# Rotary step of a hybrid decoder: rotation by TensorE against half-swapped copies made by SBUF transfers

## The chip, the cores and the metric

One core of a Trainium2 chip runs the whole program in one launch. The metric is the device time of that launch in microseconds (us), the median of three runs. Engines are named as in the profile: PE (TensorE matmul), PEld (its weight loads), DVE (VectorE), ACT (ScalarE), POOL (GpSimd), and SP (SyncE, which issues most transfers).

## The reference, cut to what matters

Two layers, each with three groups of heads (mLSTM, RWKV-7, sparse attention), for 512 prompt tokens and 8 x 8 sample tokens, T = 576 in all. The sparse attention needs its queries and two of its keys with a rotary position code, on heads of 64:

```
def rope(x, pos):
    half = HEAD_DIM // 2
    inv = ROPE_THETA ** (-jnp.arange(half, dtype=jnp.float32) / half)
    ang = pos.astype(jnp.float32)[:, None] * inv[None, :]
    cos = jnp.cos(ang)[None, :, None, :]
    sin = jnp.sin(ang)[None, :, None, :]
    x1 = x[..., :half].astype(jnp.float32)
    x2 = x[..., half:].astype(jnp.float32)
    return jnp.concatenate([x1 * cos - x2 * sin, x2 * cos + x1 * sin], -1).astype(x.dtype)
...
        q_rot = rope(q_raw, pos)
        kv4 = jnp.stack([kv4[:, :, 0], kv4[:, :, 1], rope(kv4[:, :, 2], pos), kv4[:, :, 3]], 2)
        wkv = jnp.stack([rope(wkv[:, :, 0], pos), wkv[:, :, 1]], 2)
```

In the kernel's layout (channels on the partitions, tokens along a row) that is six tiles of 128 x 576 per layer: four of queries, one selection key, one window key. Beside it the same stage computes the compressed keys and values: a hidden product over 16 positions of two heads (`cmp_w1`), SiLU, and a small second product (`cmp_w2`).

## The kernel before, in words

Each engine has its own program, written out by hand, layer after layer; semaphores join them. `Chain` makes an engine wait for its own last instruction before the next one. Per layer the order is: input projection, mLSTM, RWKV, then the stage of the compressed keys (`cmp_pe`, `cmp_act`, `cmp_dve`), attention of the prompt, attention of the samples, output product, feed-forward.

Ahead of the compressed-key stage stands a barrier called "half": PE, DVE, ACT and POOL each report arrival (`iteration_ends`), SP waits for all four, clears the shared semaphores and lets them go (`clear`). Its tail on PE is `hidden_values_pe`: hidden products of the values (line 1198), sums of the samples (line 1317), transposes of the normed heads (line 1517). DVE meanwhile norms the RWKV heads (`head_norm_step`, lines 1476 to 1488), updates the sample states (lines 1464 and 1465) and writes the heads' outputs (lines 1498 to 1502). POOL has nothing to do between the clearing of the mLSTM buffers and the barrier. The last RWKV product of the layer (`rw_y_pe`, line 1297) is the last reader of the buffer `KR` in `x_buf`.

In the stage itself a rotated tile is made from a product with a signed permutation matrix (`rot`) on PE into two PSUM banks (`rope_pe`, through the helper at line 512), then by DVE: the product with the sine table from PSUM (line 1593), the product with the cosine table (line 1594), the sum (line 1595). PE takes two tiles at a time, with a hidden product of the keys (`hidden_pe(0, g)`, 16 products of 128 x 296, line 1198) behind the first and the second pair. Then it waits for all six sums, transposes the two values into rows (line 1544), waits for ACT to copy them out (lines 1575 and 1576), turns the sample gates (line 1549), and waits for DVE (gates, hidden sums: lines 1219 to 1223 and 1601) and ACT (SiLU, line 1585) before the second small products (lines 1556 to 1561). DVE copies those out, and a meeting of PE, ACT and DVE ends the stage.

SP issues, behind the barrier, two loads of the residual into `x_buf`, the second weights (`cw2`), and after the six sums the two stores of keys and values.

## Time and profile before

| | |
|---|---|
| median of three runs | 2818.67 us (2816.88 to 2821.94) |
| profiled execution, its span from first to last instruction | 2815.0 us; the page lists no other time for it, and the median stands 3.67 us above the span |
| instructions in the span | 39825 |
| PE busy | 2466.2 us, 88% |
| DVE busy | 1711.8 us, 61% |
| ACT busy | 1127.9 us, 40% |
| POOL busy | 365.5 us, 13% |
| chain that ended last | PE 79%, DVE 11%, ACT 4%, the rest 6% |

The page gives shares of the whole span, over stages that have different limits. The stage of the change lies, per layer, between the first instruction behind the barrier and the meeting: 47.2 us in layer 0 (473.4 to 520.6) and about the same in layer 1 (from 1652.6). What happens there is read from the timeline of each engine in that stretch.

### The profile page before, as it was taken

To read this page: it belongs to the slowest core of one execution; us is meant where nothing else is said; L and a number is where in the kernel's file an instruction comes from. 1 tells how busy PE (TensorE), PEld (TensorE's weight loads), DVE (VectorE), ACT (ScalarE), POOL (GpSimd) and SP (SyncE) were. 2 spreads that over 40 slices of the span, in tenths; PEclk is the share of its full clock that TensorE was granted. 3 is DMA by queue.
4 is the path that set the end of the run, shared out by engine and by line. 5 is a ranking of instruction groups with operands and counts; after the bars stand their busy time and mean duration, and the time that the engine had idled before them with its cause. 6 is when DMAs were issued, how large, how long until landed. Compare 5 with 4: busy or idle time off the path is not lost.

```text
span 2815.0 us, 39825 instructions
## 1 busy us (share of the span) xinstructions
PE 2466.2 (88%) x15802; PEld 2095.7 (74%) x15802; DVE 1711.8 (61%) x2018; ACT 1127.9 (40%) x1370; POOL 365.5 (13%) x160
## 2 busy tenths in 40 slices
PE   5997788688999999889968977978699999999993
PEld 5996686434999999879957853358588888888883
DVE  6853765424544044188347555153599898989895
ACT  4441000353422122144420015432476777777773
POOL 2330000000334344233300000011100000000001
PEclk9997898696999999989969886959799999999997
DMA  4210311300222352122112113010999999999993
GB/s 151 79 62 16 129 53 52 121 25 24 88 82 95 115 158 96 64 68 87 62 42 87 53 77 114 7 38 31 379 420 393 375 387 375 385 384 384 382 371 114
DMA packets 115995, 452.28 MB, mean 161 GB/s; under 512 B 12834, under 2 KB 47522, under 8 KB 86370
## 3 DMA queue, kind: packets, MB, share of 16 engines
q1 hardware_dynamic: 110882, 431.92, 41.8%
q0 software_dynamic: 2624, 9.44, 1.0%
q10 hardware_dynamic: 2304, 8.39, 0.7%
q8 instruction: 125, 2.05, 0.3%
q14 instruction: 60, 0.49, 0.1%
HBM read 415.00 MB, written 42.95 MB: 163 GB/s over the span
## 4 chain that ended last, share of the span: by engine, by line
PE 79%; DVE 11%; ACT 4%; issue 2%; DMA 2%; POOL 1%; another core or an unknown queue 1%; SPq 0%; DVEq 0%; ACTq 0%; POOLq 0%; PEldq 0%
PE ps_buf L512 31%; PE ps_buf L2376 12%; PE ps_buf L2380 6%; PE ps_buf L2407 6%; PE ps_buf L1163 3%; PE ps_buf L2413 3%; PE ps_buf L1198 2%; ACT arena L1737 2%; PE ps_buf L1653 2%; PE ps_buf L1687 1%; PE ps_buf L1151 1%; PE ps_buf L2391 1%; PE ps_buf L1840 1%; PE ps_buf L1642 1%
## 5 line engine op out<-in xcount | busy, mean ns | idle before, releaser
L512 PE MATMUL ps_buf<-xh_buf,whl_buf 128*128 128x288 f32 x3392 | 612.4, 301 | 38.0 <-DVEq L165 34.1
L2498 DVE TENSOR_TENSOR ring_lo<-ring,high_buf 128x2048 fp32r<-128x2048 f32 (+2 forms) x288 | 594.5, 2108 | 53.1 <-ACT high_buf L2454 50.6
L2454 ACT CAST high_buf<-ring 128x2048 fp32r<-128x2048 f32 (+2 forms) x288 | 503.2, 1764 | 128.6 <-PE ps_buf L2380 70.5
L512 PEld LDWEIGHTS ps_buf<-xh_buf,whl_buf 128*128 128x128 f32 x3392 | 507.3, 191 | 49.6 <-issue 30.3
L500 POOL TENSOR_TENSOR whl_buf<-arena,whl_buf 128x1024 fp32r<-128x1024 f32 (+1 forms) x114 | 299.2, 2624 | 561.2 <-ACTq L165 560.5
L512 PE MATMUL ps_buf<-xl_buf,whl_buf 128*128 128x288 f32 x1696 | 368.3, 299 | 0.0
L497 ACT CAST whl_buf<-arena 128x1024 fp32r<-128x1024 f32 (+1 forms) x114 | 124.8, 1094 | 478.8 <-PE ps_buf L512 466.7
L2376 PE MATMUL ps_buf<-high_buf,xbh_buf 128*128 128x512 f32 (+1 forms) x768 | 290.0, 378 | 5.2 <-ACT high_buf L2454 5.2
L2376 PE MATMUL ps_buf<-high_buf,xbl_buf 128*128 128x512 f32 (+1 forms) x768 | 288.3, 375 | 0.0
L512 PEld LDWEIGHTS ps_buf<-xl_buf,whl_buf 128*128 128x128 f32 x1696 | 275.4, 191 | 0.0
L2380 PE MATMUL ps_buf<-ring_lo,xbh_buf 128*128 128x512 f32 (+1 forms) x768 | 197.0, 378 | 0.1
L2407 PE MATMUL ps_buf<-high_buf,ht_buf 128*128 128x512 f32 x704 | 181.2, 397 | 0.0
L500 POOL TENSOR_TENSOR whl_buf<-cols_buf,whl_buf 128x1024 fp32r<-128x1024 f32 x16 | 39.7, 2483 | 1004.6 <-ACTq L165 1004.3
L2376 PEld LDWEIGHTS ps_buf<-high_buf,xbh_buf 128*128 128x128 f32 x768 | 144.9, 189 | 28.5 <-issue 5.6
L2376 PEld LDWEIGHTS ps_buf<-high_buf,xbl_buf 128*128 128x128 f32 x768 | 144.9, 189 | 23.0
L2380 PEld LDWEIGHTS ps_buf<-ring_lo,xbh_buf 128*128 128x128 f32 x768 | 141.0, 188 | 25.2 <-DVE ring_lo L2498 3.6
L2407 PEld LDWEIGHTS ps_buf<-high_buf,ht_buf 128*128 128x128 f32 x704 | 129.8, 188 | 28.5
L512 PE MATMUL ps_buf<-hh_buf,whl_buf 128*128 128x288 f32 x704 | 123.0, 296 | 0.0
L2302 POOL DMA_INDIRECT yg_buf<-d_ys,slot_buf x10 | 9.4, 937 | 806.6 <-DMA d_ys<-yb_buf 791.0
L512 PEld LDWEIGHTS ps_buf<-hh_buf,whl_buf 128*128 128x128 f32 x704 | 103.5, 188 | 0.0
L2413 PE MATMUL ps_buf<-ring_lo,ht_buf 128*128 128x512 f32 x352 | 97.7, 396 | 0.0
L1642 PE MATMUL ps_buf<-cols_buf 64*128 64x128 f32 (+3 forms) x256 | 64.7, 591 | 27.9 <-ACTq L165 27.9
(536 smaller groups left out, 3536.5 us busy)
## 6 DMA issues: line engine op xcount, KB each, us to landing
ring<-d_moe_up SPq DMA_DIRECT2D x128, 1024.0 KB, 7.3
ring<-d_moe_dn SPq DMA_DIRECT2D x80, 1024.0 KB, 7.3
ring<-d_moe_up SPq DMA_DIRECT2D x64, 768.0 KB, 6.5
arena<-d_w_in SPq DMA_DIRECT2D x54, 512.0 KB, 3.6
arena<-d_w SPq DMA_DIRECT2D x44, 512.0 KB, 3.7
arena<-d_w SPq DMA_DIRECT2D x16, 704.0 KB, 4.0
arena<-d_pages_c SPq DMA_DIRECT2D x64, 128.0 KB, 2.0
cols_buf<-d_w_out SPq DMA_DIRECT2D x16, 512.0 KB, 3.7
```

Of the source, the lines that this page charges most:

```text
L497: a(nc.scalar.copy(part(slot, 0, nk, size), src), *sig)
L500: g(nc.gpsimd.tensor_tensor(part(slot, 1, nk, size), src, part(slot, 0, nk, size).bitcast(F32), ALU.subtract), *sig)
L512: last = nc.tensor.matmul(ps_buf[0:rows, b + a_, 0:HALF], w, m[:, a_ * HALF:(a_ + 1) * HALF], start=start, stop=stop)
L1163: last = pe.matmul(ps_buf[0:n, 3 * s_ + b, c], l_[0:n, c], r_[0:n, c], start=True, stop=True)
L1198: last = nc.tensor.matmul(bank(4 * j + 2 * g + half, 9 * 32 + 8), cw1[j][:, 8 * half + p_, :], ckb[:, :, j, g, 8 * p_:8 * p_ + 8], start=p ...
L1642: pe.matmul(bank(b + g, n), qrot[lo:lo + 64, h, t0:t0 + P], cols[lo:lo + 64, keys(w), 0:n], start=True, stop=False)
L2376: pe.matmul(ps_buf[:, o + w, 0:n], x_[:, b % 2, 4 * q + k, :], high_part(u)[:, n * k:n * k + n], start=q == 0 and k == 0 and i == 0, stop= ...
L2380: last = pe.matmul(ps_buf[:, o + w, 0:n], XBH[:, b % 2, 4 * q + k, :], low_part(u)[:, n * k:n * k + n], start=False, stop=q == 1 and k == 3)
L2407: pe.matmul(ps_buf[:, 6 + h, 0:512], t_[:, f, :], high_part(u)[:, c], start=f == 0 and i == 0, stop=False)
L2413: last = pe.matmul(ps_buf[:, 6 + h, 0:512], HTH[:, f, :], low_part(u)[:, c], start=False, stop=f == FC - 1)
L2454: ac.copy(high_part(n), ring[:, 2048 * slot:2048 * slot + unit_cols(n % BLOCK_UNITS)])\
L2498: ve.tensor_tensor(low_part(n), ring[:, at:at + unit_cols(n % BLOCK_UNITS)], high_part(n).bitcast(F32), ALU.subtract).then_inc(S("moe_lo"), 1)
```

## The change

The sine table gets its sign in the rows of the first half of each head, and the permutation matrix goes. For the four queries SP copies, ahead of the barrier, each 32-partition half of a head to the place of the other half in the free part of `x_buf` (`swq`; four transfers of 32 x 2304 numbers, once the last RWKV product is done), and POOL multiplies the copies by the signed sine, in place, before it reports to the barrier. For the two keys the same is done behind the barrier (`swk` in the arena, four transfers of 32 x 2 x 576, two POOL products). DVE is left with the cosine product and the sum for each tile. On PE the six rotations go, the value transposes stand first, and the turn of the gates stands between the two hidden products. The residual loads move behind the stores of keys and values, as the copies lie in their place. ACT waits for the first four sums before it copies rotated sample queries.

```
-    c["sin"] = np.tile(np.sin(ang), (4, 1))
+    c["sin"] = np.tile(np.concatenate([-np.sin(ang), np.sin(ang)], 0), (2, 1))
...
+        swq = x_buf[:, 0:4 * T].rearrange("p (i t) -> p i t", t=T)
+        swk = Space(arena, sp4.at, sp4.at + 2 * T).take(2, T)
...
+        SWAP = [(32, 0), (0, 32), (96, 64), (64, 96)]
+
+        def swap_sp(eng, dst, src, sem):
+            for to, of in SWAP:
+                eng.dma_start(dst[to:to + 32], src[of:of + 32]).then_inc(S(sem), 16)
+
+        def swap_q_pool(g, l):
+            nc.gpsimd.wait_ge(S("swap_q"), 64)
+            if l == 0:
+                nc.gpsimd.wait_ge(S("g_in"), 48)
+            for i in range(4):
+                g(nc.gpsimd.tensor_tensor(swq[:, i, :], swq[:, i, :], tb("sin"), ALU.mult), S("swap_sin"))
+
+        def swap_k_pool(g):
+            nc.gpsimd.wait_ge(S("swap_k"), 64)
+            for i in range(2):
+                g(nc.gpsimd.tensor_tensor(swk[:, i, :], swk[:, i, :], tb("sin"), ALU.mult), S("swap_sin"))
...
         def cmp_pe():
             pe = nc.tensor
-            def rope_pe(r_):
-                if r_ >= 2:
-                    pe.wait_ge(S("rope_out"), r_ - 1)
-                wide(4 + 2 * (r_ % 2), tb("rot"), cols[:, ROPED[r_][0], :]).then_inc(S("rope_rot"), 1)
-
-            rope_pe(0)
-            rope_pe(1)
-            hidden_pe(0, 0).then_inc(S("cmp_hid"), 1)
-            rope_pe(2)
-            rope_pe(3)
-            hidden_pe(0, 1).then_inc(S("cmp_hid"), 1)
-            rope_pe(4)
-            rope_pe(5)
-            pe.wait_ge(S("rope_out"), 6)
             for w, c in enumerate((CSV, CWV)):
...
             last.then_inc(S("at_vrows"), 1)
+            hidden_pe(0, 0).then_inc(S("cmp_hid"), 1)
             pe.wait_ge(S("at_gspread"), 4)
             pe.wait_ge(S("at_vrows_out"), 1)
...
             last.then_inc(S("at_gates"), 1)
+            hidden_pe(0, 1).then_inc(S("cmp_hid"), 1)
             pe.wait_ge(S("at_rows_out"), 1)
...
+                if w:
+                    ac.wait_ge(S("rope_out"), 4)
...
             for r_, (c, q) in enumerate(ROPED):
-                ve.wait_ge(S("rope_rot"), r_ + 1)
-                b = 4 + 2 * (r_ % 2)
-                dst = cols[:, c, :] if q is None else qrot[:, q, :]
-                v(ve.tensor_tensor(halves(rtmp), two(b), halves(tb("sin")), ALU.mult))
+                ve.wait_ge(S("swap_sin"), r_ + 1)
+                dst, turned = (cols[:, c, :], swk[:, r_ - 4, :]) if q is None else (qrot[:, q, :], swq[:, q, :])
                 v(ve.tensor_tensor(dst, cols[:, c, :], tb("cos"), ALU.mult))
-                v(ve.tensor_tensor(dst, dst, rtmp, ALU.add), S("rope_out"))
+                v(ve.tensor_tensor(dst, dst, turned, ALU.add), S("rope_out"))
...
                     ml_pool(g)
+                    swap_q_pool(g, l)
                     iteration_ends(eng, "half")
+                    swap_k_pool(g)
                     wo_pool(g)
...
+                    eng.wait_ge(S("rw_y"), len(TILES))
+                    swap_sp(eng, swq, cols[:, CNQ:CNQ + 4, :], "swap_q")
                     eng.wait_ge(S("rw_final"), 1)
...
                     clear("half")
-                    for k in range(2):
-                        eng.dma_start(x[:, 4 * k:4 * k + 4, :], A["x1" if l else "x"][:, 4 * k:4 * k + 4, :])\
-                            .then_inc(S("wo_residual"), 16)
+                    swap_sp(eng, swk, cols[:, CSK:CWK + 1:CWK - CSK, :], "swap_k")
                     ld(cw2.rearrange("p a b -> p (a b)"), "cw2", l, "cw2_in")
                     eng.wait_ge(S("rope_out"), 6)
...
+                    for k in range(2):
+                        eng.dma_start(x[:, 4 * k:4 * k + 4, :], A["x1" if l else "x"][:, 4 * k:4 * k + 4, :])\
+                            .then_inc(S("wo_residual"), 16)
```

On PE, in layer 0, from the barrier to the second small products, the order before (L512 with `cols_buf,tab` is the rotation, L1198 the hidden product, L1544 the value transposes, L1549 the gates):

```order
L512 MATMUL ps_buf<-cols_buf,tab 128x288 x4
L1198 MATMUL ps_buf<-arena,n_buf 128x296 x16
L512 MATMUL ps_buf<-cols_buf,tab 128x288 x4
L1198 MATMUL ps_buf<-arena,n_buf 128x296 x16
L512 MATMUL ps_buf<-cols_buf,tab 128x288 x4
L1544 MATMUL ps_buf<-tab,cols_buf 128x128 x4
L1544 MATMUL ps_buf<-tab,cols_buf 64x128
L1544 MATMUL ps_buf<-tab,cols_buf 128x128 x4
L1544 MATMUL ps_buf<-tab,cols_buf 64x128
L1549 MATMUL ps_buf<-tab,arena 128x24 x2
L1556 MATMUL ps_buf<-arena 64x279
```

And the same place after the change, where lines are those of the changed kernel (L1194 is the hidden product, L1550 the gates, L1558 the second small products):

```order
L1544 MATMUL ps_buf<-tab,cols_buf 128x128 x4
L1544 MATMUL ps_buf<-tab,cols_buf 64x128
L1544 MATMUL ps_buf<-tab,cols_buf 128x128 x4
L1544 MATMUL ps_buf<-tab,cols_buf 64x128
L1194 MATMUL ps_buf<-arena,n_buf 128x296 x16
L1550 MATMUL ps_buf<-tab,arena 128x24 x2
L1194 MATMUL ps_buf<-arena,n_buf 128x296 x16
L1558 MATMUL ps_buf<-arena 64x279
```

The twelve wide rotation products are gone, and the transposes have moved ahead of both hidden products.

On SP, from the last load ahead of the barrier to the first window load of the next stage, before (the ISA rows are the clearing at the barrier):

```order
L2868 DMA x_buf<-d_cw 128x2048
L2870 DMA d_o_Sp<-arena 128x256
L2871 DMA d_o_Ss<-arena 128x2048
L2669 ISA x7
L2674 ISA x2
L2874 DMA x_buf<-d_x 128x2304 x2
L2838 DMA arena<-d_cw 128x128
L2878 DMA d_o_kv<-cols_buf 128x2304
L2879 DMA d_o_wkv<-cols_buf 128x1152
L2885 DMA arena<-d_win_k 128x512
```

After the change, the same place:

```order
L2872 DMA x_buf<-d_cw 128x2048
L1523 DMA x_buf<-cols_buf 32x2304 x4
L2876 DMA d_o_Sp<-arena 128x256
L2877 DMA d_o_Ss<-arena 128x2048
L2671 ISA x7
L2676 ISA x2
L1523 DMA arena<-cols_buf 32x2x576 x4
L2842 DMA arena<-d_cw 128x128
L2882 DMA d_o_kv<-cols_buf 128x2304
L2883 DMA d_o_wkv<-cols_buf 128x1152
L2885 DMA x_buf<-d_x 128x2304 x2
L2892 DMA arena<-d_win_k 128x512
```

Four copies stand ahead of the state stores, four behind the barrier, and the residual loads are the last of the stage.

On POOL, in layer 0, from the last clearing to the output product, after the change (before, nothing stood between L818, now L814, and the output product, L500, now L496):

```order
L812 MEMSET arena 128x1300
L813 MEMSET arena 128x260
L814 MEMSET h_buf 128x2560
L1530 TENSOR_TENSOR x_buf<-x_buf,tab 128x576 x4
L1535 TENSOR_TENSOR arena<-arena,tab 128x576 x2
L496 TENSOR_TENSOR whl_buf<-cols_buf,whl_buf 128x1024 x8
```

The first four products stand ahead of POOL's arrival at the barrier, the last two behind it.

## Rows read from the trace of the kernel before

**Rows 1.** Chain that ended last, stage of layer 0: start us, us, what.
```profile
507.50 3.60 issue
```

**Rows 2.** Timeline of PE, layer 0: start us, us, engine, line, operation [idle before <-releaser].
```profile
473.45 3.79 PE L512 MATMUL ps_buf<-cols_buf,tab 128*128 128x288 f32 x8 [2.08 <-SPq L2669]
477.07 8.14 PE L1198 MATMUL ps_buf<-arena,n_buf 128*128 128x296 f32 x32
...
501.07 2.40 PE L1544 MATMUL ps_buf<-tab,cols_buf 128*128 128x128 f32 x10 [4.01 <-DVEq L165]
505.48 1.01 PE L1549 MATMUL ps_buf<-tab,arena 24*128 24x24 f32 x4 [2.01 <-ACTq L1577]
511.11 1.16 PE L1556 MATMUL ps_buf<-arena 128*64 128x279 f32 x2 [4.61 <-issue]
...
514.25 0.69 PE L1556 MATMUL ps_buf<-arena 128*64 128x279 f32 x2
...
515.76 0.30 PE L1561 MATMUL ps_buf<-arena 128*31 128x64 f32 x5
```

**Rows 3.** Timeline of PE, the same stage in layer 1.
```profile
1652.59 4.18 PE L512 MATMUL ps_buf<-cols_buf,tab 128*128 128x288 f32 x8 [2.06 <-SPq L2669]
...
1690.77 1.16 PE L1556 MATMUL ps_buf<-arena 128*64 128x279 f32 x2 [4.61 <-issue]
```

**Rows 4.** Timelines of DVE, then ACT, in the stage of layer 0 (same columns).
```profile
476.54 0.76 DVE L1594 TENSOR_TENSOR cols_buf<-cols_buf,tab 128x576 f32<-128x576 f32 x1
477.33 0.76 DVE L1595 TENSOR_TENSOR cols_buf<-cols_buf,arena 128x576 f32<-128x576 f32 x1
...
509.03 0.16 DVE L1219 COPY small<-ps_buf 128x1 f32<-128x1 f32 x1
...
478.13 1.18 ACT L1572 ACTIVATE arena<-arena,small 128x279 f32<-128x279 f32 x2
```

**Rows 5.** Stretches: us, PE, PEld, DVE, ACT, POOL busy, granted clock, DMA share, GB/s.
```profile
474.00:477.00 3.00, 3.00 (x8) 2.17 (x7) 1.22 (x2) 2.50 (x7) 0.00 (x0) 0.55 0.81 243
477.00:485.00 8.00, 8.00 (x33) 6.10 (x33) 3.33 (x5) 2.17 (x3) 0.00 (x0) 1.00 0.51 212
...
495.00:501.00 6.00, 2.06 (x9) 1.29 (x7) 4.54 (x6) 0.00 (x0) 0.00 (x0) 0.97 0.00 0
...
511.00:514.00 3.00, 2.90 (x25) 2.09 (x26) 0.00 (x0) 0.00 (x0) 0.00 (x0) 0.50 0.00 0
...
1657.00:1665.00 8.00, 8.00 (x32) 6.08 (x31) 2.50 (x4) 1.31 (x3) 0.00 (x0) 0.95 0.39 159
```

**Rows 6.** Timelines of PE, then DVE, ahead of the barrier in layer 0.
```profile
442.83 0.28 PE L1297 MATMUL ps_buf<-arena,cols_buf 64*64 64x64 f32 x2
...
450.78 1.49 DVE L1488 TENSOR_TENSOR h_buf<-h_buf,small 128x1280 f32<-128x1280 f32 x1
...
462.09 0.81 DVE L1500 TENSOR_SCALAR n_buf<-ps_buf,small 128x512 f32<-128x512 f32 x1 [2.04 <-PE ps_buf L1517]
...
471.48 1.07 DVE L1498 SCALAR_TENSOR_TENSOR n_buf<-ps_buf,small,cols_buf 128x512 f32<-128x512 f32 x2 [0.27 <-PE ps_buf L1517]
```

**Rows 7.** Timelines of POOL, then DVE, in the input projection of layer 0.
```profile
99.88 2.35 POOL L500 TENSOR_TENSOR whl_buf<-arena,whl_buf 128x1024 fp32r<-128x1024 f32 x1 [8.47 <-ACTq L165]
...
99.92 2.86 DVE L689 TENSOR_TENSOR cols_buf<-arena 128x512 f32<-128x512 f32 x1
...
106.76 0.69 DVE L689 TENSOR_TENSOR cols_buf<-arena 128x512 f32<-128x512 f32 x1
```

**Rows 8.** Transfers by line (count, KB each, median us to landing), then SP's queue (timeline).
```profile
arena<-d_pages_c SPq DMA_DIRECT2D x64, 128.0 KB, 2.0
...
x_buf<-d_x SPq DMA_DIRECT2D x6, 1152.0 KB, 6.5
...
d_o_kv<-cols_buf SPq DMA_DIRECT2D x2, 1152.0 KB, 4.2
...
473.55 0.82 SPq L2874 DMA_DIRECT2D x_buf<-d_x  x2
```

More of the change, by code:

```diff
@@ L72, in tables @@
     c["onesbd"] = (i[:, None] // HD == i[None, :] // HD) * 1.0
-    rot = np.zeros((P, P))
-    for o in (0, HD):
-        for d in range(HD // 2):
-            rot[o + d + HD // 2, o + d] = -1.0
-            rot[o + d, o + d + HD // 2] = 1.0
-    c["rot"] = rot
     pos = np.concatenate([np.arange(SEQ), np.tile(PAST + np.arange(TS), NB)]).astype(np.float32)
```

## The prediction

> **What bounds the kernel now.** I read the page first, for the shares, then the chain that ended last, then the timelines of PE, DVE, ACT and SP in the stage behind the "half" barrier, then the granted clock by stretch, and last the places where POOL and DVE work at the same time. The stage is one chain of turns. PE rotates two tiles (3.79 us for the first four products, at the low clock), makes a hidden product of 8.14 us, and so on [rows 2]. Behind the last pair the chain leaves PE: six DVE instructions of 0.76 us [rows 4] keep PE idle for 4.01 us ahead of the value transposes; ACT's copies keep it idle for 2.01 us ahead of the gates; DVE and ACT keep it idle for 4.61 us ahead of the second small products [rows 2]. The chain calls 3.60 us of that last gap "issue" [rows 1], but the timelines show DVE's hidden sums and ACT's SiLU there: DVE starts the last sum at 509.03 and PE follows at 511.11, 2.08 us later [rows 2, 4]. So in this stage the rotation's products and every hand-over behind them lie on the path, while SP and POOL are idle or hidden.
>
> **The change on PE, layer 0.** From PE's first instruction (473.45) to the second small products (511.11) it is 37.66 us now [rows 2]. After the change the same stretch holds, in order:
> - the transposes, 2.40 us at the low clock [rows 2]. PE starts at the same moment, after the same 2.08 us at the barrier, so I keep the low clock: 0.55 over 474 to 477, then 1.00 [rows 5], which is 1.2 GHz and then 2.4 GHz. PE had been idle ahead of it.
> - the first hidden product, 8.14 us, and about 0.4 us more, since its first 0.8 us still falls before 476.7, where a mean of 0.55 over three us puts the rise.
> - the gates, 1.01 us. They need ACT's copies of the values. ACT is busy until 479.31 [rows 4], and the copies then take about the 2.01 us that PE waited for them [rows 2], so they are out by 481.4; PE comes at 484.4. The wait is hidden.
> - the second hidden product, 8.14 us.
> - DVE's last hidden sum and ACT's SiLU, 2.08 us, and about 0.3 us for hand-overs.
>
> Sum 2.40 + 8.54 + 1.01 + 8.14 + 2.08 + 0.3 = 22.5 us, a gain of 15.2 us.
>
> **Layer 1.** From 1652.59 to 1690.77 it is 38.18 us [rows 3]. The clock there rises later: 0.95 over 1657 to 1665 [rows 5] puts it near 1657.8. The hidden product then starts at 1655.0 with 2.8 us at half speed, 1.4 us lost instead of 0.4. Sum 23.5 us, a gain of 14.7 us.
>
> **Second small products.** Their first half takes 3.14 us now (511.11 to 514.25), at a granted 0.50; their second half, the same work, 1.81 us (514.25 to 516.06), after the clock has risen [rows 2, 5]. After the change PE works without a gap for some 16 us, at 1.00 for most of it, and then waits 2.2 us. The nearest row is the end of the rotations: PE stops at 497.06 behind two hidden products, and the clock still stands at 0.97 over 495 to 501 [rows 2, 5]. I take the high clock, 1.3 us per layer; the other end is nothing.
>
> **DVE.** Six sine products go. Cosine product and sum are 0.79 us apart [rows 4], so four query tiles take 6.4 us from the barrier and are done by 480. The two key tiles wait for their copies. SP issues those four at 473.55, 0.41 us each as it now issues the residual [rows 8], until 475.2. A copy between places in SBUF is in no row here. Its bounds are 2.0 us (128 KB) and 6.5 us (1152 KB, one of a pair) [rows 8]; these are 144 KB each, so I take 2.3. POOL's product of 128 x 1024 takes 2.35 us [rows 7], so 576 columns about 1.35 us: key products at 478.9 and 480.2, at most 4.2 us later. The last sum is out by 482 to 487, then two clears, 0.6 us by my estimate. DVE owes PE the gates and the first hidden sum, some 2.3 us, before the second hidden product ends at 493.3, so it may be as late as 491. Cost nothing, the hidden products being the cover; without it, up to the lateness.
>
> **ACT and SP.** ACT's rotated copies wait for four sums, at 480; ACT comes to them at 481 or later. The residual loads move behind the six sums and land around 492; they are read only in the output product, behind both attention stages. The second weights stood behind them and now land earlier. Cost nothing.
>
> **Ahead of the barrier.** The last RWKV product ends at 443.11 [rows 6]. SP issues four copies of 288 KB by about 444.9; bounds 4.2 us (1152 KB leaving in one piece) and 6.5 us [rows 8]: landing at 449 to 451.5, four POOL products, done at 455 to 457. DVE, the last now, arrives at 472.55 [rows 6]. POOL's new arrival has 15 us of cover.
>
> But POOL's products fall beside DVE's normalisation. Where the two meet now, they do not share: a DVE sum that takes 0.69 us alone took 2.86 us when a 2.35 us POOL product had started 0.04 us earlier, ending 0.55 us behind it [rows 7]. By that row a DVE instruction with both operands in SBUF waits out the running POOL product. Three such DVE instructions follow 450.78 (the scaling by the norm at line 1488 and two updates at line 1465), and each meets what is left of one product, so I expect 1 to 1.5 us. PE's transposes release the next DVE work only at 462.09, and DVE idles 2.04 us there [rows 6]. So it costs nothing; at worst all four products hold DVE up, 4 x 1.4 - 2.04 = 3.6 us per layer. The Trainium skill ("SBUF — State Buffer", section "SBUF: two separate sides") speaks against the change here: the pair of ports that VectorE and GpSimd share is an exclusive lock, taken by whoever starts first and held for the whole instruction, and the other waits. The row shows one half of that, DVE waiting for POOL; by the rule POOL waits for DVE too, the two would take turns, and each of the three DVE instructions would wait for one product at most, so that the worst would be 3 x 1.35 - 2.04 = 2.0 us per layer, by my estimate.
>
> **Sum.** 15.2 + 14.7 + 2 x 1.3 = 32.5 us. The span goes from 2815.0 to 2782.5; the median of the runs stands 3.67 us above the span, so 2786.2, about 1.2% faster. Later stages start earlier with their loads, since SP issues those behind the same meeting.
>
> **Rivals.**
> 1. *The shared port costs what it can, or the clock gives nothing.* POOL's products hold DVE for 3.6 us more per layer, PE's transposes behind DVE come late, and the second small products run at the low clock. For it: the 2.86 us row. Against it: the 2.04 us of idle time and the granted 0.97 beside an idle PE. Gain 29.9 - 7.2 = 22.7 us: 2796. Chance 0.17, between 2790 and 2797.
> 2. *The copies are slow, and the barrier waits for POOL.* Each copy touches only 32 partitions on either side, and no row shows such a transfer. The residual pair moved 2304 KB in 6.5 us [rows 8], 363 GB/s over 16 DMA engines, 23 GB/s for one. If a copy ran on a single engine, the query copies would take 52 us, landing at 497, and POOL would be done at 502.5: the barrier 30 us late. The key copies would then take 26 us and the stage would last about as long as now: 60 us in all, 2879. With two engines it would still be a gain (barrier 4 us late, key copies 13 us, some 9 us won per layer), so it decides between one and two. The Trainium skill ("DMA: Bandwidth & Descriptors", section "Why a DMA increments its semaphore by 16 and not by 1") says that a transfer runs on the largest number of engines up to 16 that divides its slowest dimension on both sides; for 32 rows that would be 16. No run here shows it; by that rule this rival falls. Chance 0.05.
> 3. *The rotation stays the bound on DVE.* If the key copies land 25 us after their issue instead of 2.3, the key products end at 503, DVE comes to the gates at 505.4 instead of 484, and with 0.9 us for the gates, 1.4 for the first sum and 2.08 behind it the second small products start at 509.8 instead of 495.9. The gain left is 1.3 us per layer: 2816. Only a queue behind other transfers would do that, and nothing is in front of these. A change that does not do what it says would look like this too. Chance 0.05, from 2800 to no change.
>
> **How the numbers follow.** The forecast has 0.73: 2786, from 2781 (the clock stays high for the whole small product of layer 1 and the gates as well) to 2790 (no clock gain, a little of the port). The range takes in rival 1 and 2 us of spread between runs: 2780 to 2798. A measurement here tells about 0.2%, 5.6 us, from no change. Faster: the forecast, rival 1 and most of rival 3, 0.93; same: the rest of rival 3, 0.02; slower: rival 2, 0.05.
>
> **What would show it.** Right: in the PE timeline the stage from the barrier to the second small products takes 22 to 24 us, the two hidden products separated only by the gates; query copies land within 8 us; POOL's four products end over 10 us before the barrier opens; the pair of small products takes about 3.7 us. Wrong: PE idle by more than 3 us between the barrier and the small products, a barrier released by POOL, PE's transposes at line 1517 behind a DVE that has no idle time left, or a copy of 144 KB that takes over 10 us.

## The result, and the profile after

The changed kernel takes 2775.98 us (median of four runs, 2770.01 to 2787.65), the kernel before, run beside it, 2817.78 us (2811.07 to 2821.94). The ratio is 0.9862, with a 95% interval of 0.9842 to 0.9882: faster, by 1.4%. The forecast was 2786, the range 2780 to 2798; the time lies below both.

The profiled execution took 2787.65 us and is the longest of the four, which matters below. The page, its first part:

```profile
span 2785.8 us, 39760 instructions
...
PE 2455.9 (88%) x15754; PEld 2089.9 (75%) x15754; DVE 1708.2 (61%) x2006; ACT 1128.0 (40%) x1370; POOL 386.0 (14%) x172
```

PE lost 10.3 us of work, POOL gained 20.5 us, and the span is 29.2 us shorter: most of what went is not PE's work but PE's idle time.

Timeline of PE in the stage of layer 0, the answer to [rows 2]. L1513 is the transposes of the normed heads ahead of the barrier, L1544 the value transposes, L1194 the hidden product, L1550 the gates, L1558 and L1563 the second small products, L1698 the first product of the next stage:

```profile
473.98 2.72 PE L1513 MATMUL ps_buf<-tab,h_buf 128*128 128x128 f32 x10 [5.88 <-DVEq L1499]
478.77 2.37 PE L1544 MATMUL ps_buf<-tab,cols_buf 128*128 128x128 f32 x10 [2.07 <-SPq L2671]
480.93 9.99 PE L1194 MATMUL ps_buf<-arena,n_buf 128*128 128x296 f32 x32
490.86 0.62 PE L1550 MATMUL ps_buf<-tab,arena 24*128 24x24 f32 x4
491.41 8.24 PE L1194 MATMUL ps_buf<-arena,n_buf 128*128 128x296 f32 x32
501.76 1.16 PE L1558 MATMUL ps_buf<-arena 128*64 128x279 f32 x2 [2.11 <-issue]
...
504.91 0.79 PE L1558 MATMUL ps_buf<-arena 128*64 128x279 f32 x2
...
506.51 0.30 PE L1563 MATMUL ps_buf<-arena 128*31 128x64 f32 x5
511.39 6.53 PE L1698 MATMUL ps_buf<-arena,cols_buf 64*128 64x32 f32 x64 [4.58 <-DVEq L528]
```

The same in layer 1, the answer to [rows 3]:

```profile
1641.29 2.37 PE L1544 MATMUL ps_buf<-tab,cols_buf 128*128 128x128 f32 x10 [2.06 <-SPq L2671]
1643.45 9.01 PE L1194 MATMUL ps_buf<-arena,n_buf 128*128 128x296 f32 x32
...
1663.29 0.66 PE L1558 MATMUL ps_buf<-arena 128*64 128x279 f32 x2 [2.11 <-issue]
...
1671.38 3.84 PE L1698 MATMUL ps_buf<-arena,cols_buf 64*128 64x32 f32 x34 [4.58 <-DVEq L528]
```

The waits of 4.01 and 2.01 us ahead of transposes and gates [rows 2] are gone, and the last one is 2.11 us instead of 4.61. From the barrier to the small products it is 501.76 - 478.77 = 22.99 us, and 22.00 us in layer 1. Stage length below always means PE's first instruction behind the barrier to its first of the next stage: 32.62 and 30.09 us now, 47.19 and 48.31 before. That is 32.8 us less for both layers.

Stretches of the changed kernel (columns as in [rows 5]): the query copies of layer 0, its stage, its small products, then stage and small products of layer 1:

```profile
446.40:454.00 7.60, 7.60 (x23) 5.52 (x24) 6.59 (x7) 0.58 (x2) 0.00 (x0) 0.73 0.70 155
478.70:511.40 32.70, 25.94 (x131) 19.20 (x132) 18.91 (x38) 9.97 (x23) 3.11 (x2) 0.86 0.42 147
501.50:506.80 5.30, 5.04 (x52) 3.49 (x52) 0.00 (x0) 0.11 (x1) 0.00 (x0) 0.68 0.20 83
1641.20:1671.40 30.20, 23.42 (x132) 17.56 (x132) 18.92 (x38) 9.97 (x23) 3.11 (x2) 0.90 0.46 159
1663.20:1666.80 3.60, 3.51 (x52) 2.44 (x52) 0.00 (x0) 0.00 (x0) 0.00 (x0) 1.00 0.53 222
```

The two stages of the kernel before, same view:

```profile
473.40:520.60 47.20, 31.98 (x154) 23.93 (x154) 21.32 (x44) 9.96 (x23) 0.00 (x0) 0.82 0.23 89
1652.50:1700.90 48.40, 33.10 (x154) 24.29 (x155) 21.32 (x44) 9.96 (x23) 0.00 (x0) 0.78 0.22 87
```

A stretch of the kernel before, same view, from the value transposes to the small products:

```profile
501.00:511.00 10.00, 3.41 (x14) 2.83 (x14) 3.67 (x14) 4.70 (x14) 0.00 (x0) 0.50 0.43 177
```

This stretch, whose waits are gone, stood at the low granted clock (0.50 of full speed), so what is left has a higher mean: 0.86 and 0.90 where it was 0.82 and 0.78. The small products of layer 1 are at 1.00 now, those of layer 0 at 0.68, as part of them still runs at the low level.

SP's queue and POOL in layer 0:

```profile
446.38 3.48 SPq L1523 DMA_DIRECT2D x_buf<-cols_buf  x4
...
478.87 2.64 SPq L1523 DMA_DIRECT2D arena<-cols_buf  x4
```

```profile
454.05 2.73 POOL L1530 TENSOR_TENSOR x_buf<-x_buf,tab 128x576 f32<-128x576 f32 x1 [226.33 <-DMA x_buf<-cols_buf]
456.95 1.40 POOL L1530 TENSOR_TENSOR x_buf<-x_buf,tab 128x576 f32<-128x576 f32 x1 [0.18 <-POOL x_buf L1530]
...
460.13 2.37 POOL L1530 TENSOR_TENSOR x_buf<-x_buf,tab 128x576 f32<-128x576 f32 x1 [0.18 <-POOL x_buf L1530]
483.64 1.40 POOL L1535 TENSOR_TENSOR arena<-arena,tab 128x576 f32<-128x576 f32 x1 [21.15 <-DMA arena<-cols_buf]
```

Transfers by line, the answer to [rows 8]:

```profile
x_buf<-d_x SPq DMA_DIRECT2D x6, 1152.0 KB, 9.0
...
x_buf<-cols_buf SPq DMA_DIRECT2D x8, 288.0 KB, 4.6
...
arena<-cols_buf SPq DMA_DIRECT2D x8, 144.0 KB, 2.6
```

DVE in the stage of layer 0, the answer to [rows 4]:

```profile
476.81 1.07 DVE L1494 SCALAR_TENSOR_TENSOR n_buf<-ps_buf,small,cols_buf 128x512 f32<-128x512 f32 x2 [0.27 <-PE ps_buf L1513]
478.77 0.76 DVE L1596 TENSOR_TENSOR cols_buf<-cols_buf,tab 128x576 f32<-128x576 f32 x1 [0.90 <-SPq L2671]
...
483.87 1.79 DVE L1596 TENSOR_TENSOR cols_buf<-cols_buf,tab 128x576 f32<-128x576 f32 x1
485.70 1.85 DVE L1597 TENSOR_TENSOR cols_buf<-cols_buf,x_buf 128x576 f32<-128x576 f32 x1
...
490.18 0.76 DVE L1597 TENSOR_TENSOR cols_buf<-cols_buf,arena 128x576 f32<-128x576 f32 x1
```

POOL is done with the queries at 460.13 + 2.37 = 462.50, and DVE, the last to arrive, finishes its work ahead of the barrier at 477.9, so the cover, the time by which POOL is ready ahead of the barrier, was 15.4 us. DVE's last sum ends at 490.94, 12.2 us behind the barrier's opening. Two DVE instructions of 0.76 us took 1.79 and 1.85 while POOL multiplied the keys, as DVE and POOL take turns; the hidden product of PE covers it.

So the stage behaved as forecast, and the time did not. The question for the runs was first where the rest of the gain came from, and then what each part of the change is worth.

### The profile page after: what moved, and what is told of

It is laid out like the page before. It is cut to its first block, busy times and chain, and to the rows that moved or that the text cites. A ratio compares the mean times of both kernels' runs of the same rounds, so it can differ in the third digit from the quotient of the medians.

```text
span 2785.8 us, 39760 instructions
## 1 busy us (share of the span) xinstructions
PE 2455.9 (88%) x15754; PEld 2089.9 (75%) x15754; DVE 1708.2 (61%) x2006; ACT 1128.0 (40%) x1370; POOL 386.0 (14%) x172
## 3 DMA queue, kind: packets, MB, share of 16 engines
q10 hardware_dynamic: 2304, 8.39, 0.7%
## 4 chain that ended last, share of the span: by engine, by line
PE 79%; DVE 10%; ACT 4%; issue 2%; DMA 2%; POOL 1%; another core or an unknown queue 1%; SPq 0%; DVEq 0%; ACTq 0%; POOLq 0%; PEldq 0%
PE ps_buf L508 31%; PE ps_buf L2378 12%; PE ps_buf L2382 6%; PE ps_buf L2409 6%; PE ps_buf L1159 3%; PE ps_buf L2415 3%; PE ps_buf L1194 3%; ACT arena L1739 2%; PE ps_buf L1655 2%; PE ps_buf L1689 1%; PE ps_buf L1147 1%; PE ps_buf L1842 1%; PE ps_buf L2393 1%; PE ps_buf L1852 1%
## 5 line engine op out<-in xcount | busy, mean ns | idle before, releaser
L496 POOL TENSOR_TENSOR whl_buf<-arena,whl_buf 128x1024 fp32r<-128x1024 f32 (+1 forms) x114 | 297.9, 2613 | 563.9 <-ACTq L159 563.2
L496 POOL TENSOR_TENSOR whl_buf<-cols_buf,whl_buf 128x1024 fp32r<-128x1024 f32 x16 | 39.7, 2479 | 465.5 <-ACTq L159 465.1
L2640 DVE TENSOR_TENSOR cols_buf<-ps_buf,h_buf 128x576 f32<-128x576 f32 x22 | 16.7, 758 | 118.7 <-PE ps_buf L508 118.5
```

The source lines that it names most:

```text
L496: g(nc.gpsimd.tensor_tensor(part(slot, 1, nk, size), src, part(slot, 0, nk, size).bitcast(F32), ALU.subtract), *sig)
```

## The experiments

Each was run beside the kernel before. Stage lengths are of the profiled execution, layer 0 and layer 1, in us; "outside" is its span less both.

| run | median us (lowest to highest) | ratio [95%] | stage | outside |
|---|---|---|---|---|
| before (first profile) | 2817.78 | 1 | 47.19, 48.31 | 2719.5 |
| after (first profile) | 2775.98 | 0.9862 [0.9842, 0.9882] | 32.62, 30.09 | 2723.1 |
| e1_again | 2776.03 (2769.92 to 2787.18) | 0.9866 [0.9838, 0.9895] | 30.78, 30.68 | 2712.3 |
| e2_order_back | 2796.69 (2788.15 to 2799.61) | 0.9936 [0.9911, 0.996] | 37.36, 37.63 | 2711.3 |
| e3_copies_only | 2816.47 (2810.26 to 2818.23) | 1.0004 [0.999, 1.0018] | 47.17, 47.12 | 2714.2 |
| e4_small_split | 2772.16 (2766.71 to 2774.1) | 0.9849 [0.9818, 0.988] | 25.83, 26.83 | 2712.2 |
| e5_before_look | 2809.22 (2805.95 to 2822.16) | 1.0004 [0.9988, 1.0021] | 48.35, 48.05 | 2707.7 |
| e6_after_again | 2779.82 (2774.47 to 2782.44) | 0.9887 [0.9862, 0.9912] | 30.67, 30.65 | 2718.0 |
| e7_late_copies | 2781.79 (2773.3 to 2786.34) | 0.9894 [0.9867, 0.9921] | 29.83, 29.78 | 2721.2 |
| e8_small_split_act | 2756.81 (2745.87 to 2771.42) | 0.981 [0.9777, 0.9842] | 25.20, 26.19 | 2703.2 |
| e9_behind_barrier | 2801.55 (2786.1 to 2807.36) | 0.9954 [0.9938, 0.997] | 40.92, 40.37 | 2719.0 |
| e10_products_on_dve | 2776.03 (2772.09 to 2787.48) | 0.9882 [0.9857, 0.9906] | 30.21, 30.28 | 2709.7 |
| e11_small_split_again | 2771.38 (2760.78 to 2777.07) | 0.9852 [0.9825, 0.9879] | 27.10, 25.87 | 2714.0 |
| e12_small_split_act_again | 2760.36 (2759.1 to 2771.65) | 0.9813 [0.9791, 0.9834] | 26.10, 26.49 | 2717.2 |

### The two kernels unchanged: e1, e5, e6

> The changed kernel once more, timed in five rounds. In the two profiled executions the stage behind the barrier is shorter by 14.6 us in layer 0 and 18.2 us in layer 1, 32.8 us together, and the rest of the program is 3.6 us longer; the four timed runs, though, stand about 39 us below those of before. Stage theory: the gain is the stage alone, and the further 6 us are spread of the granted clock between executions. Then the ratio to before comes out at 0.987 to 0.990 (2781 to 2790 us) and the stretches outside the two stages have the same length in both kernels, give or take what the granted clock makes of them. Clock theory (the rival): the change also raises the granted clock outside the stage, in every execution. Then the ratio stays at 0.984 to 0.987, and a new profile shows the stretches outside the stages shorter than before by 5 us or more.

> The kernel before, unchanged, profiled a second time. The stage takes 47 to 48.5 us per layer again. Theory (what the change gives is the stage, 33 to 34 us of the two layers together, and the rest of the difference between the medians is the spread of executions): the time outside the stage lies in the band that the five profiles so far span, 2705 to 2720 us. Rival (the change also raises the granted clock of the rest of the program): outside the stage it is at least 5 us longer than in every profile of the changed kernel, above 2718. Ratio to the kernel before 0.998 to 1.002.

> The changed kernel, unchanged, a third time. Both theories: stage 30 to 33 us per layer. Spread alone: ratio 0.986 to 0.990, so that with all rounds together the difference comes nearer to 34 us than to 42. Raised clock in the rest: ratio 0.985 to 0.987, and the difference of the medians stays at 38 us or more.

The stage is 61.3 to 62.7 us for both layers in the three profiles of the changed kernel (mean 61.8) and 95.5 and 96.4 in the two of the kernel before (mean 96.0): a gain of 34.1 us. Outside the stage the program takes 2707.7 and 2719.5 us before, 2712.3 to 2723.1 after; the longest stretch of all is one of the changed kernel. So the profiles give no support to a rest of the program that the change speeds up. All executions together say the same: the kernel before ran 67 times, from 2797.51 to 2829.13, mean 2813.2 (standard deviation 6.2), median 2812.9; the changed kernel 16 times, from 2769.92 to 2787.65, mean 2778.1 (5.4), median 2779.1. The difference of the means is 35.1 us with an error of some 3 (twice the root of 6.2²/67 + 5.4²/16), and the stage's 34.1 lies inside. Single ratios did not decide it: that of e1, 0.9866, lies in the band that I had given to the rival (a rest of the program that runs at a higher clock), that of e6, 0.9887, in the band of the stage alone. With all executions together, the extra gain seen with the first few is no more than their spread.

### The order on PE put back: e2

The copies and products stay; transposes and gates go behind both hidden products again.

```
+            hidden_pe(0, 0).then_inc(S("cmp_hid"), 1)
+            hidden_pe(0, 1).then_inc(S("cmp_hid"), 1)
+            pe.wait_ge(S("rope_out"), 6)
             for w, c in enumerate((CSV, CWV)):
...
-            hidden_pe(0, 0).then_inc(S("cmp_hid"), 1)
...
-            hidden_pe(0, 1).then_inc(S("cmp_hid"), 1)
```

> The copies and the POOL products stay; on PE the value transposes and the gates stand behind both hidden products again, and the transposes wait for all six sums, as before. Stage theory: the hand-over to ACT (2.0 us), the gates, DVE's two hidden sums (2.7 us) lie on the path again, about 5 us per layer: second small products about 28 us behind the barrier instead of 22 to 23, and 10 us slower than the changed kernel in all, ratio to before 0.990 to 0.992. Rival (all of the gain comes from taking the rotation off PE and the sine products off DVE): the same time as the changed kernel.

Timeline of PE in layer 0 (L1547 transposes, L1552 gates, L1559 small products):

```profile
482.55 1.26 PE L1547 MATMUL ps_buf<-tab,cols_buf 128*128 128x128 f32 x10
485.82 0.92 PE L1552 MATMUL ps_buf<-tab,arena 24*128 24x24 f32 x4 [2.01 <-ACTq L1580]
491.36 1.16 PE L1559 MATMUL ps_buf<-arena 128*64 128x279 f32 x2 [4.62 <-issue]
```

The waits of 2.01 and 4.62 us are back, as [rows 2] had them; the 4.01 us ahead of the transposes stays away, since no product in PSUM has to be rotated behind the hidden products. The stage is 75.0 us for both layers, 13.2 longer than with the new order (mean 61.8). By the profiles, then, the copies in place of the PE rotations give 96.0 - 75.0 = 21.0 of the 34.1 us, the order 13.2. About 4 of these 13.2 come from the small products, which run at the low clock again: from their first to the next stage it is 10.27 us here and 8.09 in e6. The executions split the gain otherwise: the six of e2 have a mean of 2795.7, 17.5 below the kernel before and 17.6 above the changed one, each with an error of some 4, at a mean clock of 0.908 against 0.913. The profiled execution was the fastest of the six (2788.15). So the order is worth 13 to 18 us, and more than the 10 that I had expected.

### The copies alone: e3

The kernel before, with all eight copies and six POOL products beside its rotation on PE, their results not used, and with the residual loads behind the stores as in the change:

```
+                    eng.wait_ge(S("rw_y"), len(TILES))
+                    swap_sp(eng, swq, cols[:, CNQ:CNQ + 4, :], "swap_q")
...
+                    swap_q_pool(g, l)
                     iteration_ends(eng, "half")
+                    swap_k_pool(g)
```

> The kernel before, with the rotation on PE, plus the eight copies and the six POOL products of the change, whose results nobody reads (the residual loads move behind them, DVE waits for the key copies before it rotates the keys in place, and for the POOL products behind its last sum). Stage theory: the copies and products are covered, no change within 2 us per layer, ratio 0.998 to 1.002. Port theory (the rival): POOL's products hold DVE up ahead of the barrier and in the rotation, 2 to 4 us per layer, ratio 1.0015 to 1.003. If the barrier waited for POOL, it would be 5 us or more.

POOL, then DVE, ahead of the barrier in layer 0:

```profile
450.59 1.40 POOL L1536 TENSOR_TENSOR x_buf<-x_buf,tab 128x576 f32<-128x576 f32 x1 [223.39 <-DMA x_buf<-cols_buf]
452.17 2.44 POOL L1536 TENSOR_TENSOR x_buf<-x_buf,tab 128x576 f32<-128x576 f32 x1 [0.18 <-POOL x_buf L1536]
```

```profile
450.59 2.75 DVE L1490 TENSOR_TENSOR h_buf<-h_buf,small 128x1280 f32<-128x1280 f32 x1
...
454.92 2.35 DVE L1467 TENSOR_TENSOR arena<-arena,small 128x1024 f32<-128x1024 f32 x1
...
461.91 0.81 DVE L1502 TENSOR_SCALAR n_buf<-ps_buf,small 128x512 f32<-128x512 f32 x1 [0.48 <-PE ps_buf L1519]
```

The first DVE instruction (1.49 us alone, [rows 6]) starts together with a POOL product, waits out its 1.40 us and ends at 453.34; the next POOL product starts at 452.17 and lasts 2.44 us, ending 1.27 us behind DVE. Each waits for the other in turn. The DVE instruction of 2.35 us takes 1.23 alone in the same trace. DVE's idle time ahead of the heads' outputs shrank from 2.04 us [rows 6] to 0.48, and from the first of these instructions to those outputs it is 461.91 - 450.59 = 11.32 us, as before (462.09 - 450.78 = 11.31, [rows 6]): DVE's idle time pays for all of it. Stage and time stay the same: where they stand, copies and products cost nothing that these runs tell (ratio 0.999 to 1.0018).

### The cover taken away, in part and wholly: e7, e9

e7 issues the query copies behind the sample states' last update (`rw_final`) instead of behind the last RWKV product. e9 issues them behind the barrier, ahead of the key's, and POOL starts its products there:

```
-                    eng.wait_ge(S("rw_y"), len(TILES))
-                    swap_sp(eng, swq, cols[:, CNQ:CNQ + 4, :], "swap_q")
...
                     clear("half")
+                    swap_sp(eng, swq, cols[:, CNQ:CNQ + 4, :], "swap_q")
                     swap_sp(eng, swk, cols[:, CSK:CWK + 1:CWK - CSK, :], "swap_k")
...
-                    swap_q_pool(g, l)
                     iteration_ends(eng, "half")
+                    swap_q_pool(g, l)
```

> The half-swapped query copies are issued only after the final values of the RWKV tail, with the key's copies, so that the 15 us of barrier no longer cover copies and GpSimd products. Theory (cover): copies land 4 to 6 us after the barrier, the four query products follow on GpSimd, the two key products behind them, and the key's sum and the next stage's first matmul come 4 to 7 us later per layer than in the changed kernel; time 8 to 14 us longer, ratio 0.990 to 0.992. Rival (copies and products cost nothing wherever they stand): stage 30 to 33 us per layer and ratio 0.986 to 0.989.

> The query copies are issued behind the barrier, ahead of the key's, and GpSimd starts its products behind the barrier. Issue of all eight copies ends 6 us behind the barrier, the query copies land about 8 us behind it and the key's about 9; four query products (1.4 to 2.2 us each) and two key products follow on GpSimd, so that VectorE's last sum comes 18 to 20 us behind the barrier, where it came 12 us behind it. VectorE's tail (gates, two hidden sums) moves behind that. Theory (the cover of 15 us is worth little, because the second hidden sum, 20 us behind the barrier, is the next thing anyone waits for): 0 to 3 us per layer, ratio 0.988 to 0.990. Rival (the cover is what pays for copies and products, as the prediction had it): 5 us or more per layer, ratio 0.991 or more.

My expectation for e7 was wrong about where the edit puts the copies: `rw_final` comes some 14 us ahead of the barrier, not at it. POOL's last query product, then the DVE instruction that it hinders most, in e7:

```profile
466.40 1.41 POOL L1530 TENSOR_TENSOR x_buf<-x_buf,tab 128x576 f32<-128x576 f32 x1 [0.18 <-POOL x_buf L1530]
```

```profile
461.59 1.77 DVE L1498 TENSOR_TENSOR n_buf<-n_buf,arena 128x512 f32<-128x512 f32 x1
```

PE's last transposes ahead of the barrier, which wait for DVE:

```profile
465.16 2.72 PE L1513 MATMUL ps_buf<-tab,h_buf 128*128 128x128 f32 x10 [7.67 <-DVEq L1499]
```

POOL ends at 467.81, and DVE, still the last to arrive, at 469.06. So 1.2 us of the cover are left, and POOL does not hold the barrier. But its products now stand beside DVE instructions that PE waits for: PE's idle time ahead of these transposes is 7.67 us where it was 5.88, and 7.66 in layer 1. The barrier thus opens 1.8 us later per layer, 3.6 in all, ahead of the stretch that the table calls the stage. The times agree with that but do not tell it from nothing: the mean of e7 lies 3.2 us above that of the changed kernel, with an error of some 5.

e9 is the kernel that has no cover. Its DVE and PE in the stage of layer 0:

```profile
478.97 0.76 DVE L1596 TENSOR_TENSOR cols_buf<-cols_buf,tab 128x576 f32<-128x576 f32 x1 [10.28 <-POOLq L159]
479.76 1.84 DVE L1597 TENSOR_TENSOR cols_buf<-cols_buf,x_buf 128x576 f32<-128x576 f32 x1
481.75 1.73 DVE L1596 TENSOR_TENSOR cols_buf<-cols_buf,tab 128x576 f32<-128x576 f32 x1
...
496.12 0.16 DVE L1215 COPY small<-ps_buf 128x1 f32<-128x1 f32 x1
```

```profile
499.66 1.16 PE L1558 MATMUL ps_buf<-arena 128*64 128x279 f32 x2 [9.47 <-issue]
```

DVE stands idle for 10.28 us, since its first wait is ahead of even the cosine products, and then works in turns with POOL, 1.73 to 1.85 us for 0.76. The first hidden sum, which in the changed kernel is done long before the second hidden product ends, starts at 496.12, and PE waits 9.47 us for the two sums and the SiLU behind them instead of 2.11. That is 9 to 10 us per layer, some 22 us in the time against the changed kernel's 2779.1: the rival that I had put against my own theory for this run, and what the prediction claimed. I had reckoned the last sum at 18 to 20 us behind the barrier's opening; it ended 24.6 us behind it (494.23 less 469.59), since the sums could not start ahead of the first product and each of the two engines waited for the other's turn.

### Without POOL: e10

```
-                ve.wait_ge(S("swap_sin"), r_ + 1)
+                ve.wait_ge(S("swap_k" if q is None else "swap_q"), 64)
                 dst, turned = (cols[:, c, :], swk[:, r_ - 4, :]) if q is None else (qrot[:, q, :], swq[:, q, :])
+                v(ve.tensor_tensor(turned, turned, tb("sin"), ALU.mult))
...
-                    swap_q_pool(g, l)
                     iteration_ends(eng, "half")
-                    swap_k_pool(g)
```

> The six sine products move from GpSimd to VectorE, each ahead of its sum; the copies stay. Six more operations of about 0.8 us on VectorE, but no sum and no RWKV operation waits for GpSimd's port any more. Theory (VectorE has slack up to the second hidden sum): last sum 14 to 16 us behind the barrier, stage 30 to 33 us per layer as in the changed kernel, ratio 0.987 to 0.989. Rival (VectorE becomes the bound, GpSimd is needed): 3 to 5 us more per layer, ratio 0.990 to 0.992.

DVE in layer 0, ahead of the barrier and at the last sum:

```profile
456.70 0.81 DVE L1496 TENSOR_SCALAR n_buf<-ps_buf,small 128x512 f32<-128x512 f32 x1 [2.04 <-PE ps_buf L1513]
...
482.10 0.76 DVE L1598 TENSOR_TENSOR cols_buf<-cols_buf,arena 128x576 f32<-128x576 f32 x1
```

With all six sine products on DVE the last sum ends 14.8 us behind the barrier's opening (482.86 less 468.06) where it ended at 12.2; no instruction takes longer than alone. Stage and time are those of the changed kernel. Of the change's parts the move to GpSimd is the one that pays nothing: it brings the last sum forward by 2.6 us, and DVE has the room without that, as PE needs it only behind the second hidden product.

### What bounds the stage now: e4, e11, e8, e12

In the changed kernel's chain PE is followed by DVE's sum and ACT's SiLU (2.11 us) and, behind the small products, by DVE's copies (4.58 us). e4 and e11 split the second small products by head, so that the first head does not wait for the last SiLU, nor its copies for the second head (the values' results go to PSUM banks of their own, 6 and 7). e8 and e12 do the same and put the copies of the values on ACT (the last line).

```
-            pe.wait_ge(S("cmp_silu"), 4)
+                pe.wait_ge(S("cmp_silu"), 3 + g)
...
-            last.then_inc(S("cmp_kv"), 1)
+                last.then_inc(S("cmp_kv"), 1)
...
-            ve.wait_ge(S("cmp_kv"), 1)
+                ve.wait_ge(S("cmp_kv"), g + 1)
...
+                a(ac.copy(cvt[0:CMP, :, g, :], ps_buf[0:CMP, 6 + g, :].rearrange("p (s d) -> p s d", s=8)))
```

> The changed kernel, with the second small products parted by key head: the first half waits for three SiLU results instead of four, has banks of its own (6 and 7 for the values), and signals DVE by itself. Stage theory (the path behind the second hidden product is DVE's sum and ACT's SiLU, PE's small products, DVE's copies): PE's first half fills the 2.1 us of idle time and DVE's first copies run beside PE's second half, so 4 to 5 us less per layer, 8 to 10 us in all. Rival (DVE is what ends the stage): the copies only move, less than 2 us per layer.

> The run with the second small products split by head, and the copies of the values out of PSUM put on ScalarE, where VectorE has the key's sums, products and copies behind one another. If VectorE's tail sets the next stage's first matmul, the stage loses another 0.7 to 1.4 us per layer: 25 us, time 2769 to 2772, ratio 0.983 to 0.985. Rival (the tail waits for the last small product, not for VectorE): same as that run, 26 to 27 us per layer, ratio 0.985.

> The run with the second small products split by head, unchanged, in one call with the next. Stage 25.9 to 26.9 us per layer again; time 2768 to 2776, mean granted clock .911 to .915.

> The same with the copies of the values on ScalarE, unchanged, a second time. Its stage was 1.4 us of the two layers shorter, its time 15 us. Theory (the 15 us are chance in the granted clock outside the stage): 2766 to 2774, within 4 us of the run beside it, mean clock .911 to .915. Rival (this order raises the granted clock in the rest of the program each time): 2750 to 2762, mean clock .918 or more.

PE in e4, layer 0:

```profile
489.88 0.68 PE L1558 MATMUL ps_buf<-arena 128*64 128x279 f32 x2
...
492.02 0.69 PE L1558 MATMUL ps_buf<-arena 128*64 128x279 f32 x2 [0.33 <-ACTq L159]
...
496.27 2.12 PE L1698 MATMUL ps_buf<-arena,cols_buf 64*128 64x32 f32 x27 [2.45 <-DVEq L528]
```

The wait of 2.11 is 0.33, that of 4.58 is 2.45, and the stage loses 9 us in both layers together (61.8 to 52.8, mean of e4 and e11). The copies on ACT take the last wait to 1.74 us and the stage to 52.0 (mean of e8 and e12), 0.8 us less. But the time falls by 11 us more: the mean of 11 executions is 2759.6 at a mean clock of 0.919, that of the split alone, 9 executions, 2771.0 at 0.913. That is more than I had expected of e8. The difference, 11.3 us with an error of some 5.5, came both times (14.0 us between the means of e8 and e4, 8.2 between e12 and e11), so the rival expected for e12 (2750 to 2762) holds, although the one execution that was profiled there is its longest and shows nothing of it. Where the clock was the same, the times were too: 2760.78 in e11 at 0.920, 2757.26 to 2760.36 in e8 and e12 at 0.920. So, as far as the one execution of e11 at that clock can tell, most of these 11 us go with the granted clock of the rest of the program. Why this kernel is granted more of it is open. It is the fastest version here, 1.9% faster than the kernel before.

## Why the prediction was right about the stage and wrong about the time

**The PE stretch was right.** Forecast 22.5 and 23.5 us, measured 22.99 and 22.00, in the other two profiles 22.56 to 22.69. Inside, two terms were off against each other. In layer 0 the clock rose later than a loss of 0.4 us allowed: the first hidden product took 9.99 us (9.58 and 9.70 in e6 and e1), not 8.54. In layer 1 it took 9.01 (9.57 and 9.60), where I had reckoned 9.54. The gates took 0.62 us, not 1.01, as they now stand in a stretch at the full clock, and the hand-over 2.11, not 2.38.

**The clock in the small products was half right.** I gave 1.3 us per layer. In the profiled execution the pair of layer 0 got nothing (501.76 to 506.81, 5.05 us, where it took 4.95), and that of layer 1 took 3.51 us, behind the same 2.11 us of idle time. It had taken 5.55 there (1690.77 to 1696.32), since the clock rose later than in layer 0, so it gained 2.0 us and not 1.3. In e1 and e6 both layers had the short pair. So the size of this term is a matter of the execution, and it is why the stages of the first profile are 1.3 us longer than those of e1 and e6.

**The sum of the stage was right.** Forecast 32.5 us, measured 32.8 in the first pair of profiles and 34.1 over all. That the first pair comes so near is luck: by layer it has 14.6 and 18.2 us where the forecast has 16.5 and 16.0, and the two errors cancel.

**Copies, DVE and the port went as said, with terms that were too small.** SP took 0.87 us for a query copy and 0.66 for a key copy where I took the 0.41 of the residual; landing took 4.6 and 2.6 us. The query products ended 16.1 us behind the first issue where I had some 13. The keys' products ended 6.3 and 8.2 us behind the barrier, not 5.4 and 6.7. The cover (15.4 us, forecast 15) took it all. DVE's waits for POOL were 1.26 and 1.12 us in e3, 2.4 together where I expected 1 to 1.5, and vanish into DVE's idle time as the prediction said. In the changed kernel's own profile it was POOL that waited in layer 0 (its products of 2.73 and 2.37 us); in layer 1 DVE's idle time shrank to 0.50 us. The Trainium skill ("SBUF — State Buffer", section "SBUF: two separate sides") had the lock on both engines. The trace agrees: the 2.44 us of POOL in e3 show the half that the row of before did not.

**The rivals fell.** Rival 1 (port and clock): e3 puts the port, where the products stand, at nothing that the time tells; e7 shows 1.8 us per layer for it where DVE has no idle time left. Rival 2 (slow copies): a query copy of 288 KB landed 4.6 us after its issue, 64 GB/s, where one engine's share by the residual pair was 23. Between the first issue and POOL's start the 16 engines were busy for 0.70 of the time with these four copies alone (155 GB/s over 7.6 us is their 1152 KB); two engines for each copy could give 0.50 at most. By the Trainium skill ("DMA: Bandwidth & Descriptors", section "Why a DMA increments its semaphore by 16 and not by 1") a transfer runs on the largest number of engines up to 16 that divides its slowest dimension, which is 16 for 32 rows. The trace fits that, but does not count the engines of one copy. What the barrier's cover is worth e9 shows, 9 to 10 us per layer. Rival 3: PE waits for nothing of DVE's rotation.

**The failed step is the last line of the sum: "the median of the runs stands 3.67 us above the span, so 2786.2", with "2 us of spread between runs" in the range.** The base was three executions whose median, 2818.67, lies 5.8 us above that of the 67 executions here, 2812.9, and the four executions of the changed kernel had a median 3.1 us below that of 16. Executions of one kernel spread with a standard deviation of 5 to 6 us. The sum of 32.5 us off the broader base gives 2780.4; the broader median of the changed kernel is 2779.1. So the 10.2 us between 2786.2 and the measured 2775.98 are 5.8 from the base, 3.1 from the draw of four, both chance as far as these runs tell, and 1.3 from the sum. The 3.67 us were no constant of the program either: in every run here the time of the profiled execution is 1.8 to 1.9 us above its span, which makes it 2816.88 for the span of 2815.0, the lowest of the three; the other 1.79 are its distance from their median. No large term of the kernel was missing: a range for few executions, from a base of few, has to hold some 6 us on either side of the sum, and 2786 with 2780 as its end did not.

## What to carry to other kernels

When work is moved off a chain, count the waits that it brought with it: in the two stages of the first pair of profiles PE's busy time fell by 15.7 us and the stages by 32.8, and the order of what stayed was worth 13 to 18. Transfers and products that a barrier covers cost nothing that the time tells where DVE has idle time to give (e3), 1.8 us per layer in the trace where PE waits for DVE beside them (e7), and 9 to 10 behind the barrier (e9). Work given to POOL beside a busy DVE may be worth no more than the same work on DVE (e10). A forecast needs the spread of executions as a term of its own: three that agree within 5 us of one another do not bound it.

## What the runs showed of the hardware

- The same program takes different times in different executions, and the granted clock goes with it: PE's first instruction behind the first barrier stood at 466.06 us in one profile of the kernel before (e5, mean clock 0.911) and at 473.45 in the other (0.907). The mean clock of the kernel before went from 0.901 (2829.13 and 2826.77 us) to 0.917 (2797.51 us).
- A copy between places in SBUF over 32 partitions on either side: 0.87 us of SP's queue and 4.6 us to landing for 288 KB, 0.66 and 2.6 us for 144 KB.
- POOL and DVE exclude each other both ways: POOL's product of 128 x 576 takes 1.40 us alone, 2.44 behind DVE; DVE's instruction of 0.76 us takes 1.73 to 1.85 in turns with POOL. DVE's instruction with one operand in PSUM was not held: two of 64 x 512 took 1.41 us together in e3, from 453.48 on, beside a POOL product that ran to 454.61, and 1.40 in the kernel before, where POOL was idle.
- The residual loads took 9.0 us (median) instead of 6.5 [rows 8], now that they are issued behind the stores of keys and values. In e3, which moves them in the same way, it is 8.7. That they share the engines with those stores is the likely reason; no run tried it.
